# The second norm before the MLP: x1 turned through a diagonal, and the place of three weight splits

**Profile.** One profiled execution on the slowest core, in us unless ns is written; L12 is line 12 of the kernel. 1 busy time (PEld: TensorE's weight loads), 2 busy tenths in 40 slices (PEclk: granted clock), 3 DMA queues, 4 the chain that ended last, 5 costly groups with the idle time before them and its releaser, 6 DMA issues.

```text
span 399.3 us, 5060 instructions; the slowest of 8 cores (393.4 to 399.3 us)
## 1 busy us (share of the span) xinstructions
PE 365.0 (91%) x1886; PEld 291.8 (73%) x1886; DVE 280.6 (70%) x380; ACT 213.3 (53%) x307; POOL 37.9 (9%) x48
## 2 busy tenths in 40 slices
PE   0777999997999999999999999989969999999993
PEld 0555767775768888889888887767847888888882
DVE  2566353692204589965799639988868989888874
ACT  2575142530001265857541239878359998797952
POOL 0321000065112240000000000011010000000000
PEclk9999899999999999999999999999998999999998
DMA  7999849157997059999999955699999999999901
GB/s 180 345 339 334 265 131 250 66 157 222 292 285 256 4 191 302 338 333 337 306 291 332 344 201 160 225 291 328 333 343 338 325 317 340 342 334 321 314 9 53
DMA packets 29058, 104.53 MB, mean 262 GB/s; under 512 B 3493, under 2 KB 3625, under 8 KB 28906
## 3 DMA queue, kind: packets, MB, share of 16 engines
q1 hardware_dynamic: 28522, 102.83, 79.7%
q0 software_dynamic: 368, 1.31, 1.0%
q10 hardware_dynamic: 144, 0.07, 0.1%
HBM read 103.67 MB, written 0.52 MB: 261 GB/s over the span
## 4 chain that ended last, share of the span: by engine, by line
PE 47%; issue 27%; DVE 15%; DMA 6%; ACT 3%; POOL 1%; SPq 0%; POOLq 0%; DVEq 0%; ACTq 0%
PE bank L1092 13%; PE bank L1094 12%; PE bank L1093 12%; DVE wsplit L722 7%; DMA stage<-mod_in 4%; PE bank L1302 4%; DMA stage<-xtok_in 2%; PE bank L1127 2%; PE bank L1116 1%; DVE bank L959 1%; DVE ut L722 1%; DVE z L978 1%; ACT wsplit L484 1%; ACT xt L512 1%; DVE zt L722 1%
## 5 line engine op out<-in xcount | busy, mean ns | idle before, releaser
L484 ACT ACTIVATE wsplit<-stage 128x1024 fp32r<-128x1024 f32 x61 | 63.3, 1061 | 78.1 <-PE bank L1094 44.1
L722 DVE TENSOR_TENSOR wsplit<-stage,wsplit 128x1024 fp32r<-128x1024 f32 x61 | 75.5, 1277 | 17.2 <-ACT wsplit L484 17.0
L1092 PE MATMUL bank<-xt,wsplit 128*128 128x512 f32 x128 | 52.7, 412 | 3.7 <-DVE xt L722 2.2
L1094 PE MATMUL bank<-xt,wsplit 128*128 128x512 f32 x128 | 50.6, 395 | 0.0
L1093 PE MATMUL bank<-xt,wsplit 128*128 128x512 f32 x128 | 50.6, 395 | 0.0
L722 DVE TENSOR_TENSOR wsplit<-mlp_stage,wsplit 128x1024 fp32r<-128x1024 f32 x32 | 37.4, 1220 | 6.3 <-ACT wsplit L484 6.2
L1092 PEld LDWEIGHTS bank<-xt,wsplit 128*128 128x128 f32 x128 | 24.4, 190 | 13.1 <-issue 3.7
L484 ACT ACTIVATE wsplit<-mlp_stage 128x1024 fp32r<-128x1024 f32 x32 | 31.7, 1059 | 0.0
L1094 PEld LDWEIGHTS bank<-xt,wsplit 128*128 128x128 f32 x128 | 24.4, 191 | 5.5
L1092 PE MATMUL bank<-wsplit,h2t 128*128 128x512 f32 x64 | 26.0, 406 | 2.6 <-DVE h2t L722 2.6
L1093 PEld LDWEIGHTS bank<-xt,wsplit 128*128 128x128 f32 x128 | 24.5, 191 | 4.6
(11 more groups left out here) (177 smaller groups left out, 738.2 us busy)
## 6 DMA issues: line engine op xcount, KB each, us to landing
stage<-weights_in SPq DMA_DIRECT2D x61, 512.0 KB, 10.1
mlp_stage<-weights_in SPq DMA_DIRECT2D x32, 512.0 KB, 13.1
stage<-mod_in SPq DMA_DIRECT2D x31, 512.0 KB, 8.6
rows_stage<-weights_in SPq DMA_DIRECT2D x15, 512.0 KB, 12.3
stage<-xtok_in SPq DMA_DIRECT2D x11, 512.0 KB, 10.4
zt_stage<-weights_in SPq DMA_DIRECT2D x8, 512.0 KB, 9.4
keys_stage<-mod_in SPq DMA_DIRECT2D x7, 512.0 KB, 11.6
x_stage<-weights_in SPq DMA_DIRECT2D x7, 512.0 KB, 9.9
```

What stands on the lines that cost most here:

```text
L484: act.activation(split_part(s, 0), staged_unit(p), ACT.Copy).then_inc(hi_made, 1)
L722: return v.tensor_tensor(into, value, high.bitcast(F32), ALU.subtract)
L1092: mm(into, stationary(0), moving(0), start=start, stop=False)
L1094: return mm(into, stationary(1), moving(0), start=False, stop=stop)
```

**Old kernel.**

| | us |
|---|---|
| median of 3 runs | 400.41 (400.24 to 401.23) |
| profiled execution, device time | 401.2 |
| its span, first to last instruction, slowest core (core 1) | 399.3 |
| spans of the 8 cores | 393.4 to 399.3 |
| TensorE matmul busy | 365.0 (91%) |
| VectorE busy | 280.6 (70%) |
| ScalarE busy | 213.3 (53%) |
| GpSimd busy | 37.9 (9%) |
| moved by DMA | 104.53 MB, mean 262 GB/s |

**Computes.**

```python
mod = cond @ ada_w[l] + ada_b[l]
sh1, sc1, gt1, sh2, sc2, gt2 = [m[:, None, :] for m in jnp.split(mod, 6, axis=-1)]
h = rms_norm(x, norm_mix_g[l]) * (1.0 + sc1) + sh1
y = retention(h, ret_w_in[j], ret_w_out[j])
x = x + (1.0 + gt1) * y                                  # x1
h = rms_norm(x, norm_mlp_g[l]) * (1.0 + sc2) + sh2       # h2
x = x + (1.0 + gt2) * squared_relu_mlp(h, mlp_w1[l], mlp_w2[l])
return rms_norm(x, final_norm_g)
```

**Modification.** x1 is no longer scaled before it is turned. VectorE writes the inverse root on a diagonal (the identity, each row times its token's inverse root), and TensorE multiplies each chunk of x1, as the stationary operand, by that diagonal, which gives the scaled chunk transposed. The first chunk goes to bank 3, chunks 1 to 3 to bank 7, chunks 4 to 7 to bank 6; the semaphore h2_turned is raised after chunks 0, 3 and 7 instead of after each half. The two scaled copies on ScalarE are gone. The splits of MLP units 0 and 1 stand before x1 on both engines; VectorE's half of the split of unit 2 stands behind the gain of the first four chunks.

```diff
--- before.py
+++ after.py
@@ -220,7 +220,8 @@
             with ExitStack() as first:
                 rowsum = sb("rowsum", [P, HALF], into=first)
 
-                sb("rowsum_pad", [P, HALF], into=first)
+                diag = sb("diag", [P, P], into=first)
+                sb("rowsum_pad", [P, HALF - P], into=first)
                 gt2_sum = sb("gt2_sum", [P, D], into=first)
             relu = sb("relu", [P, D], into=b_late)
             hid = sb("hid", [P, D], into=b_late)
@@ -293,7 +294,7 @@
         zt_done, zt_hi, zt_read = sem("zt_done"), sem("zt_hi"), sem("zt_read")
         y_done, y2_done = sem("y_done"), sem("y2_done")
         y_gated, x1_made, x1_squared, x1_sum, x1_scale = sem("y_gated"), sem("x1_made"), sem("x1_squared"), sem("x1_sum"), sem("x1_scale")
-        x1n_made, h2_turned, h2_made, h2_hi, h2_read = sem("x1n_made"), sem("h2_turned"), [sem("h2_made_dve"), sem("h2_made_act")], sem("h2_hi"), sem("h2_read")
+        diag_made, h2_turned, h2_made, h2_hi, h2_read = sem("diag_made"), sem("h2_turned"), [sem("h2_made_dve"), sem("h2_made_act")], sem("h2_hi"), sem("h2_read")
         relu_made, hid_made, hid_turned, hid_hi, hid_read = sem("relu_made"), sem("hid_made"), sem("hid_turned"), sem("hid_hi"), sem("hid_read")
         y2_gated, x2_made, x2_squared, x2_sum, x2_scale, out_made = (sem("y2_gated"), sem("x2_made"), sem("x2_squared"),
                                                                    sem("x2_sum"), sem("x2_scale"), [sem("out_made_dve"), sem("out_made_act")])
@@ -318,7 +319,7 @@
         V_BANKS = [0, 1, 7, 6]
         Z_BANKS = [5, 2, 3, 4]
         SC2_BANK, SH2_BANK = 7, 4
-        H2_BANKS = [7, 6]
+        H2_BANKS = [3, 7, 7, 7, 6, 6, 6, 6]
         HID_BANKS = [(0, 1), (3, 4)]
         HID_T_BANKS = [5, 2]
         Y2_BANKS = [7, 6]
@@ -651,15 +652,10 @@
             weights_hi(W_OUT + 7, VT - 7)
 
 
+            weights_hi(W_MLP, 2)
             for n in range(2):
                 act.wait_ge(x1_made, n + 1)
                 act.activation(x1n[:, half(n)], x1[:, half(n)], ACT.Square, accum_out=x_sq[:, 0, n:n + 1]).then_inc(x1_squared, 1)
-                if n == 0:
-                    weights_hi(W_MLP, 1)
-            weights_hi(W_MLP + 1, 1)
-            for n in range(2):
-                act.wait_ge(x1_scale, 1)
-                act.activation(x1n[:, half(n)], x1[:, half(n)], ACT.Copy, scale=x_sq[:, 0, 3:4]).then_inc(x1n_made, 1)
             weights_hi(W_MLP + 2, 1)
             act.wait_ge(mods2_done, 3)
             def h2_high(j):
@@ -669,8 +665,8 @@
 
             for j in range(4):
                 h2_high(j)
-                act.wait_ge(h2_turned, 2)
-                act.activation(h2_whole[:, chunk(4 + j)], bank[H2_BANKS[1]][:, chunk(j)], ACT.Identity,
+                act.wait_ge(h2_turned, 3)
+                act.activation(h2_whole[:, chunk(4 + j)], bank[H2_BANKS[4 + j]][:, chunk(j)], ACT.Identity,
                                scale=gains[:, 1, 4 + j:5 + j], bias=shifts[:, 1, 4 + j:5 + j]).then_inc(h2_made[1], 1)
             for j in range(4, KT):
                 h2_high(j)
@@ -1006,6 +1002,7 @@
             dve.wait_ge(mods2_done, 1)
             v.tensor_tensor(gains[:, 1, :], gains[:, 1, :], gain32[:, 1, :], ALU.mult).then_inc(mods2_done, 1)
             weights_lo(W_OUT + 7, VT - 7)
+            weights_lo(W_MLP, 2)
 
 
             dve.wait_ge(row_read, 1)
@@ -1025,24 +1022,25 @@
                     .then_inc(sum_sem, 1)
 
             row_rms(0, x1_squared, x1_sum)
-            weights_lo(W_MLP, 1)
 
             dve.wait_ge(mod_cols_done, 2)
             v.tensor_tensor(shifts[:, 1, :], bank[SH2_BANK][:, 0:KT], adab[SH2], ALU.add).then_inc(mods2_done, 1)
-            weights_lo(W_MLP + 1, 2)
+            dve.wait_ge(x1_scale, 1)
+            v.tensor_scalar(diag[:, :], ident[:, :], x_sq[:, 0, 3:4], None, ALU.mult).then_inc(diag_made, 1)
 
             dve.wait_ge(mods2_done, 3)
-            dve.wait_ge(h2_turned, 1)
 
             def h2_low(j):
                 dve.wait_ge(h2_hi, j + 1)
                 low(h2t[:, 1, j, :], h2_whole[:, chunk(j)], h2t[:, 0, j, :]).then_inc(h2_read, 1)
 
             for j in range(4):
-                v.tensor_scalar(h2_whole[:, chunk(j)], bank[H2_BANKS[0]][:, chunk(j)], gains[:, 1, j:j + 1],
+                dve.wait_ge(h2_turned, 1 if j == 0 else 2)
+                v.tensor_scalar(h2_whole[:, chunk(j)], bank[H2_BANKS[j]][:, chunk(j)], gains[:, 1, j:j + 1],
                                 shifts[:, 1, j:j + 1], ALU.mult, ALU.add).then_inc(h2_made[0], 1)
                 if j:
                     h2_low(j - 1)
+            weights_lo(W_MLP + 2, 1)
             for j in range(3, KT):
                 h2_low(j)
 
@@ -1363,11 +1361,11 @@
             mod_row(gt2_sum, (5, 2))
 
 
-            for n in range(2):
-                pe.wait_ge(x1n_made, n + 1)
-                for i in range(4):
-                    last = nc.tensor.transpose(bank[H2_BANKS[n]][:, chunk(i)], x1n[:, chunk(4 * n + i)], ident[:, :])
-                last.then_inc(h2_turned, 1)
+            pe.wait_ge(diag_made, 1)
+            for j in range(KT):
+                last = mm(bank[H2_BANKS[j]][:, chunk(j % 4)], x1[:, chunk(j)], diag[:, :], start=True, stop=True)
+                if j in (0, 3, 7):
+                    last.then_inc(h2_turned, 1)
 
             def turn_hidden(b):
                 for n in range(2):
```

**After the run.** Run time went down by 0.98%.

The changed kernel takes 396.57 us, the kernel before 400.33 us on the same chip (four runs each): 3.76 us less, a ratio of 0.9902 (95% interval 0.9882 to 0.9922). Single runs in which one half of the chip took longer at a lower clock (424.83 us here; 438.19, 423.95, 433.96 and 413.67 us further on) count in the medians but not in the ratios, which are estimated from the other runs and so need not be the quotient of the medians.

The account below looks back on a forecast made before the run. TensorE was taken to bound the kernel once the MLP starts; 1.8 us of ScalarE's lead plus 1.2 us of slack at the fourth MLP unit gave about 3 us gained, so 397.5 us, range 396.3 to 399.3.

Parts of the forecast that it names:

- the end of the inverse root: Before the first MLP product: GpSimd's inverse root was taken to end at 295.37 us, as in the kernel before.
- the pace of the eight products: In TensorE's hole before the MLP: the eight products of x1 by the diagonal cost 0.11 us apiece.
- the length of ScalarE's chain: After the second norm: ScalarE's chain of h2 stays as long as before, so it reaches the fourth MLP unit 1.8 us earlier.
- the MLP starts 2.8 us earlier: At the first MLP product: it begins at 297.25 us instead of 300.05, about 2.8 us earlier.
- The sum: From root to MLP: 295.37 + 0.4 (diagonal) + 0.28 (first product) + 1.19 (gain to MLP) is 297.25 us.
- the clock was worth 1.7 us, and most comes back: Behind TensorE's hole before the MLP: the clock of 0.57 cost about 1.7 us, most of it expected back.
- TensorE will stall for unit 3 about 1.5 us: At the fourth MLP unit, split only after h2: TensorE waits there about 1.5 us.
- the forecast of about 3 us: Whole kernel: the gain is 1.8 us of ScalarE's lead plus 1.2 us of slack at the fourth MLP unit.
- the 1.8: At the fourth MLP unit: ScalarE gets to its split only about 1.8 us earlier.
- the two splits before x1 cost VectorE only time that it has: Before x1 on VectorE: two early splits cost 2.4 us, half filling its wait; the second gate begins about when it did.
- The slower case: Early VectorE splits delay x1 by over 2 us and the clock stays low: no gain, or about 401.8 us; slower 0.04.
- the transfers end well before TensorE's work: Around the second norm and through the MLP: transfers end well before TensorE, which is busy without a gap.

**Why the prediction was right, and where its terms were off.**

The prediction was 397.5 us, 396.3 to 399.3, and faster; the kernel takes 396.57 us. The direction and most of the chain of reasons held, and the gain was 3.8 us where 2.9 was forecast; the end of the inverse root, the pace of the eight products and the length of ScalarE's chain did not hold. Distances below are in us from TensorE's first product of the shift columns (sh_sum), ahead of the MLP, in the median of 8 cores; unit n is the 128x1024 block W_MLP + n of the MLP's weights, and a split writes its high part on ScalarE, then its low part on VectorE.

**Main cause.** The measured gain comes from a shorter way between x1 and the first MLP product, and most of it from where the three weight splits stand, not from the diagonal. With the splits moved alone the kernel took 0.990 of the time of before (0.9868 to 0.9931), the same as the whole change (0.9902); with the diagonal alone, the splits at their old places, 0.9965 (0.9943 to 0.9987). From the first product of the shift columns to the end it was 108.06 us before, 106.11 with the diagonal alone, 104.75 (104.43 at best) with the splits alone, and 104.45 with both. On top of the diagonal the splits are worth 1.66 us, on top of the splits the diagonal 0.30. With the splits moved alone the MLP starts 2.70 us earlier: 0.91 because the inverse root no longer runs beside a split (0.56 us for 1.47), and 1.9 because the first gain no longer stands behind the splits of units 1 and 2 (from the root's end to the gain 3.49 us before, 1.58 then). The parts do not add up, since either of them keeps the clock up, which before was worth 1.7 us, and either runs into the wait for unit 3.

**Forecast: the MLP starts 2.8 us earlier.** It starts 3.35 us earlier (8.81 us behind the shift columns before, 5.46 after). The sum had missed one term and mis-sized another. Missed: the inverse root was taken to end where it did, but its record fell from 1.47 to 0.56 us, 0.91 less, on all eight cores. VectorE's split of unit 0, which ran beside it, had held GpSimd up. With a VectorE instruction of 0.69 us put behind the row sum of the changed kernel, the root took 0.93 us and ended 0.42 us behind that instruction, as it had ended 0.43 us behind the split before. By the Trainium skill, SBUF — State Buffer, "SBUF: two separate sides", VectorE and GpSimd share a pair of ports that one of them holds for a whole instruction, and a VectorE instruction with two operands in SBUF takes it against a GpSimd instruction that reads SBUF. The two records, 1.47 and 0.93 us against 0.56, agree. Mis-sized: the first product of x1 by the diagonal, 0.28 us in the sum, took 0.60 us from its start to VectorE's first gain (293.86 to 294.46): it is two instructions, the second 0.12 us behind the first, and about 0.2 us lay between their end and the gain. The diagonal cost 0.34 us from its start to the first product's (0.4 forecast), and from the gain to the MLP it was 1.26 us (1.19).

**Forecast: eight products at 0.11 us apiece.** This step was wrong. The record x16 stands for eight chunks: 1.86 us in all (293.86 to 295.72), 0.23 a chunk. The forecast took the 0.11 us between two instructions of a float32 row (128 of them in 14.2 us) for the pace of products. It did little harm at the start, as the first chunk's gain and split end at about the same time (295.67). But ScalarE's first gain waits for a semaphore that is raised only behind the last of the eight chunks, and ScalarE stood idle 0.68 us for it, on all eight cores.

**Forecast: the clock was worth 1.7 us, and most comes back.** Right. The clock was 0.57 in the 4 us behind the hole and is 1.00 after; the 18 products from unit 0 to unit 3 took 5.8 us, where 18 at the distance of 0.227 us make 4.1. With unread products in the two holes of the kernel before and nothing else changed, the clock was 1.00, unit 3 came 1.06 us and the end 0.90 us earlier (ratio 0.9973, 0.9949 to 0.9997). It shows that the holes (1.3 us ahead of the transposes of x1, 2.6 us behind them) lowered the clock, and that only part of the 1.7 us could be had while the start of the MLP stayed where it was. The distances between products (0.23 and 0.43 us) are those of the two levels, 2.4 and 1.2 GHz.

**Forecast: TensorE will stall for unit 3 about 1.5 us.** Near in place and size: from unit 0 to unit 3 it took 5.48 us, 1.4 more than 4.1, most of it ahead of unit 3 (a wait of 0.83 us is recorded, and 0.99 us more than the usual distance between two products). The forecast then let ScalarE reach unit 3 only 1.8 us earlier, "as its chain of h2 is as long as before". It got there 2.65 us earlier (11.12 us behind the shift columns before, 8.47 after), 0.9 of that from the root, which is what the forecast of about 3 us lacks against the measured 3.8. The other 1.7 is near the 1.8, but not for the reason given: a chain as long as before would have kept the whole lead of the start. From its first high part of h2 to unit 3 ScalarE took 2.99 us before and 3.77 after, most of the 0.78 in its wait for the last turned chunk. That the 1.8 came out is in part luck.

**Forecast: the two splits before x1 cost VectorE only time that it has.** Right where it counts: the second add to x1 begins 0.93 us behind the shift columns in both kernels (292.16 less 291.23, 291.20 less 290.27). The first add came 1.0 us later (289.50 is 1.73 us ahead of the shift columns, 289.55 only 0.72), and the second square, which the row sum waits for, began no later (1.66 us behind the shift columns before, 1.65 after). The slower case, x1 delayed and the clock still low, did not come.

**Forecast: the transfers end well before TensorE's work.** True of the kernel before, where ScalarE waits for no transfer from 300 us on. After the change it waits for the last weights on six of eight cores, 0.6 to 2.3 us in all, though TensorE does not yet wait behind unit 3. So that margin is nearly used up.

**Where the diagonal's part went.** It puts the MLP's start 0.66 us ahead of the kernel with the splits alone (5.46 against 6.11), and at unit 3 nothing is left of it (10.94 against 10.88), because unit 3 is split only behind the whole of h2, and ScalarE is through with that no earlier with the diagonal (8.47 us) than without (8.41): the 0.68 us that it waits for the last of the eight chunks eat the lead. No run gave ScalarE its chunks earlier, so this step is read from the timelines. With the way to unit 3 cleared, by earlier and shortened splits, unit 3 came at 9.69 with the diagonal and at 10.35 without. Yet the end came no earlier in the median (104.58 us, 103.44 at best): on seven of eight cores TensorE waited near the end for splits, and these for the last weight transfers, and on the worst two the end came 2.1 and 3.3 us later than in the changed kernel. These two kernels ran once each, on another chip than the splits alone, so how much of this is the chip's is not shown.

**Open.** With the splits moved alone, three cores had small waits near the end (a stretch of up to 106.04 us against 104.43), with transfers behind them. The diagonal does not keep such waits off: on the same chip the changed kernel with one VectorE instruction more had them too, on two cores (a stretch of up to 106.40 us). Whether that chip's transfers were slower in those runs is not settled, and the intervals of the two ratios do not tell the two kernels apart.

**What to carry to other kernels.**

On a short serial chain between two phases, look at what stands in the queues of the engines that the chain passes through and at what runs beside it, before making the chain's own steps cheaper: here moving work out of its way gave by itself as much as the whole change (1.0%), and the cheaper step by itself 0.35%. Follow a lead to the place where it is next taken back (here the split of unit 3, and behind it the last transfers) and count it only up to there. See also which step raises the semaphore that the next engine waits for: here ScalarE waited 0.68 us for the last of eight chunks where it needed the fifth. And when a row gives a pace, count the instructions of one product before dividing.

**What the runs showed of the hardware that was not expected.**

- A GpSimd instruction on 128x1 elements takes 0.55 to 0.56 us with VectorE idle, and ends 0.42 to 0.43 us behind a VectorE instruction with two SBUF operands that started just before it (0.93 and 1.47 us by its record).
- The clock fell behind holes of 1.3 and 2.6 us, and stayed at 1.00 behind holes of 0.84 and 1.27 us, and behind 0.37 and 0.82 us. The size of the holes alone does not tell: near the end of the kernel with the way to unit 3 cleared it fell behind holes of 0.81 and 1.15 us on core 0, and stayed at 1.00 behind 0.28 and 1.79 us on core 4.
- A float32 product of 128x128 by 128x128 is two instructions of 0.116 us each, 0.23 us a product; the float32 transposes of the kernel before are one instruction each, eight of them within 1.27 us though they waited for their second half.
